# Memory norm and all key products of a hybrid encoder layer placed inside the GLA scan

## The diff under test

The memory norm's phase is gone. Its work stands in the GLA scan: the memory is loaded at the end of the phase before, the means come first, the variance at steps 0 and 1, scale and bias at steps 3 to 6. The keys' weight tiles are loaded into the memory that held the low parts of the tokens, all eight at once, and the 32 groups of key products stand in steps 7 to 15 of the scan and behind it. The two directions' scores share one PSUM bank, as do their answers, which frees two banks. The matmuls that only kept TensorE busy in the GLA scan are dropped. The RWKV scan holds no key products; it starts with the high and low parts of the GLA output, and it issues the loads of the value tiles and of the mixer's output weights at its first step instead of its seventh. In the last phase the second inner tile is split in four parts beside the attention's output, instead of behind the norm.

```diff
-            keep_busy(0, 10)
+            pe.wait_ge(mem_in, 16)
+            for k in range(KT):
+                norm.mean(pe, k)
             pe.wait_ge(consts_in, 16)
             turn(0)
             for s in range(OTHERS):
                 turn(s + 1)
                 take(s)
-                keep_busy(s, 1)
+                if s in VARIANCE_AT:
+                    at = VARIANCE_AT.index(s)
+                    norm.variance(pe, range(4 * at, 4 * at + 4))
+                if s > SCALE_AT[-1]:
+                    if s == SCALE_AT[-1] + 1:
+                        pe.wait_ge(norm.high, KT)
+                    memory_keys.products(pe, 2)
             for s in range(OTHERS, N):
                 score(s)
                 if s < N - 1:
                     take(s)
                     turn(s + 1)
+                memory_keys.products(pe, 3)
                 answer(s)
+                memory_keys.products(pe, 1)
+            memory_keys.products(pe, 2)
+            for half in range(2):
+                pe.wait_ge(o_squared, half + 1)
+                pe.matmul(sums(half), ones[:], o_sq[:, pair(half)].rearrange("p q t -> p (q t)"), start=True, stop=True).then_inc(o_summed, 1)
+            memory_keys.products(pe, KT * memory_keys.GROUPS)
...
@@ GLA scan, VectorE, before and in the loop
+            norm.set_eps(dve)
+            norm.centre(dve)
+            for q in range(4):
+                nc.vector.scalar_tensor_tensor(bonus[:, q], bonus[:, q], vec(LNX_B, q), gate[:, q], ALU.add, ALU.mult).then_inc(offset, 1)
...
             for s in range(N):
+                if s in SCALE_AT:
+                    for k in range(2 * SCALE_AT.index(s), 2 * SCALE_AT.index(s) + 2):
+                        norm.scale(dve, k)
...
@@ GLA scan, both directions in one bank
                     if own(s):
-                        pe.wait_ge(masked[d], own(s))
+                        for e in range(2):
+                            pe.wait_ge(masked[e], own(s))
...
@@ RWKV scan, TensorE
-            for x in range(memory.AT_START):
-                key_products(memory.group(x))
...
                 for level in range(1, 5):
-                    key_products(memory.turn(4 * n + level - 1))
                     raise_level(m, level)
...
@@ RWKV scan, SyncE
-                if 0 <= n < KT - memory.RAW:
-                    memory.load(sp, memory.RAW + n)
-                if n == PREFIX - 1:
-                    values.load(sp, range(KT - 2))
-                    start_mixer(sp)
+                if n == 0:
+                    start_next(sp)
...
@@ last phase, VectorE
-            first_part(0)
-            first_part(1)
+            first_part(0, 0)
+            first_part(0, 1)
             attended.add(dve, 4, resid, ALPHA)
-            first_part(2)
-            first_part(3)
-            for n in range(5, KT):
-                attended.add(dve, n, resid, ALPHA)
+            first_part(0, 2)
+            first_part(0, 3)
+            attended.add(dve, 5, resid, ALPHA)
+            first_part(1, 0)
+            first_part(1, 1)
+            attended.add(dve, 6, resid, ALPHA)
+            first_part(1, 2)
+            first_part(1, 3)
+            attended.add(dve, 7, resid, ALPHA)
             norm3.centre(dve)
             norm3.scale_and_split(dve, xh, xl)
-            split_in(1)
```

More of the change, by code:

```diff
@@ L894, in square, with variance @@
             self.nc.scalar.activation(self.squares[:, self.pair(p)], self.x[:, self.pair(p)], ACT.Square).then_inc(self.squared, 1)
-    def variance(self, pe):
-        for k in range(KT):
+    def variance(self, pe, ks=range(KT)):
+        for k in ks:
             if k % 2 == 0:
@@ L924, in scale_and_split @@
     def scale_and_split(self, dve, xh, xl):
+        self.scale(dve, 0)
         for k in range(KT):
[L926 to L929, removed]
+            if k + 1 < KT:
+                self.scale(dve, k + 1)
+            self.low_part(dve, k, xh, xl)
     def add_bias(self, engine, k, after=1.0):
@@ L1014, in add @@
         self.nc.vector.tensor_tensor(dest[:, n], dest[:, n], self.slot(n)[:, W:], ALU.add).then_inc(self.weights.emptied, 1)
[L1017 to L1091, removed]
@@ L1695, in _, with gla_in_phase @@
             add_bonus(3)
-def gla_in_phase(nc, a, xh, xl, acc, weights, kk_b_stored, stored, gate_low, place, keep, v, q, k_out, q_in, k_in, q_st, decay, decay_back):
+def gla_in_phase(nc, a, xh, xl, acc, mem, mem_in, weights, kk_b_stored, stored, gate_low, place, keep, v, q, k_out, q_in, k_in, q_st, decay, decay_back):
     with ExitStack() as ctx:
@@ L1879, in _, with gla_scan_phase @@
                     tt(arr[:, u], arr[:, u], q[:, u].unsqueeze(1).broadcast_to([P, 2, W]), ALU.mult)
-def gla_scan_phase(nc, a, xh, v, k_out, q_in, k_in, q_st, decay, decay_back, place, out, mem):
+def gla_scan_phase(nc, a, v, k_out, q_in, k_in, q_st, decay, decay_back, place, out, mem, mem_in, make_keys, ones, vecs, g, gate, bonus, squares):
     with ExitStack() as ctx:
@@ L1897, in gla_scan_phase @@
         bank = lambda d, i: ps[:, (4 * d + i) * BANK:(4 * d + i + 1) * BANK]
-        TURN, KV, S_AT, O_AT = range(4)
+        TURN, KV, S_AT, SPARE = range(4)
+        scores, answers = (lambda d: bank(0, S_AT)[:, 2 * d * C:2 * (d + 1) * C]), (lambda d: bank(1, S_AT)[:, 2 * d * P:2 * (d + 1) * P])
         each = lambda name: [m.sem(f"{name}{d}") for d in range(2)]
-        mem_in = m.sem("mem_in")
+        rstd, eps = m.sb("rstd", [P, MEM_T]), m.sb("eps", [P, 1])
+        o_sq = m.sb("o_sq", [P, 4, W])
+        norm = TokenNorm(nc, m, "mem", mem, MEM_T, squares, rstd[:], eps[:], ones, vecs, VEC["mem_ln_g"], VEC["mem_ln_b"],
+                         bank(0, SPARE)[:, 0:MEM_T], bank(1, SPARE)[:, 0:MEM_T], LN_EPS)
+        memory_keys = make_keys(m, [bank(d, SPARE) for d in range(2)])
+        o_squared, o_summed, o_logged, o_rooted, gated, offset = (
+            m.sem(n) for n in ("o_squared", "o_summed", "o_logged", "o_rooted", "gated", "offset"))
+        pair = lambda half: slice(2 * half, 2 * half + 2)
+        vec = lambda at, q: vecs[:, at + q:at + q + 1]
+        sums = lambda half: bank(half, TURN)[:, 0:2 * W]
+        VARIANCE_AT, DEVIATION_AT, SCALE_AT = (0, 1), 2, (3, 4, 5, 6)
         consts_in, zeroed, k_zeroed = m.sem("consts_in"), m.sem("zeroed"), m.sem("k_zeroed")
@@ L1949, in _ @@
         def _(pe):
[L1950 to L1955, removed]
             def turn(s):
@@ L1999, in answer @@
                     if own(s):
-                        pe.wait_ge(added[d], own(s))
+                        for e in range(2):
+                            pe.wait_ge(added[e], own(s))
                         pe.wait_ge(updated[d], 2 * nth(s, d))
@@ L2026, in _ @@
             act.wait_ge(k_zeroed, 2)
+            norm.square(act)
             for s in range(N):
+                if s == DEVIATION_AT:
+                    norm.deviation(act)
+                if s in SCALE_AT:
+                    for k in range(2 * SCALE_AT.index(s), 2 * SCALE_AT.index(s) + 2):
+                        act.wait_ge(norm.scaled, k + 1)
+                        nc.scalar.activation(mem[:, k], mem[:, k], ACT.Identity, bias=norm.b_of(k)).then_inc(norm.high, 1)
+                if s == OTHERS:
+                    memory_keys.empty(act, 0)
+                if s == N - 1:
+                    memory_keys.empty(act, 1)
                 if s >= OTHERS:
@@ L2043, in _ @@
                     nc.scalar.copy(kt_pair[d][:], bank(d, TURN)[:, 2 * P:4 * P].rearrange("p (q h e) -> p q h e", h=2, e=C)).then_inc(rows_k[d], 1)
+            for half in range(2):
+                act.wait_ge(added[0], OWN_CHUNKS)
+                act.wait_ge(added[1], OWN_CHUNKS)
+                nc.scalar.activation(o_sq[:, pair(half)], out[:, pair(half)], ACT.Square).then_inc(o_squared, 1)
+            for half in range(2):
+                act.wait_ge(o_summed, half + 1)
+                nc.scalar.activation(o_sq[:, pair(half)], sums(half).rearrange("p (q t) -> p q t", t=W), ACT.Ln, bias=eps[:],
+                                     scale=D / GLA_DV).then_inc(o_logged, 1)
+            for half in range(2):
+                act.wait_ge(o_logged, half + 1)
+                nc.scalar.activation(o_sq[:, pair(half)], o_sq[:, pair(half)], ACT.Exp, scale=-0.5).then_inc(o_rooted, 1)
+            memory_keys.empty(act, 2)
+            memory_keys.empty(act, 3)
         @block.vector
@@ L2059, in _ @@
             nc.vector.memset(out[:], 0.0).then_inc(cleared, 1)
+            norm.set_eps(dve)
+            norm.centre(dve)
+            for q in range(4):
+                nc.vector.scalar_tensor_tensor(bonus[:, q], bonus[:, q], vec(LNX_B, q), gate[:, q], ALU.add, ALU.mult).then_inc(offset, 1)
+            dve.wait_ge(offset, 4)
+            for q in range(4):
+                nc.vector.tensor_scalar(gate[:, q], gate[:, q], vec(LNX_G, q), None, ALU.mult).then_inc(offset, 1)
             dve.wait_ge(cleared, 4)
@@ L2086, in _ @@
                 for d in range(2):
```

(106 more changed lines are left out.)

61 lines of the change are left out of this document (35 added, 26 removed).

## The program it belongs to

```python
# the mixer, GLA half
o = _gla_chunked(q, k, v, la_f) + flip(_gla_chunked(flip(q), flip(k), flip(v), flip(la_b)))
o = o * lax.rsqrt(jnp.mean(jnp.square(o), axis=-1, keepdims=True) + LN_EPS)
o = o.reshape(B, T, GLA_WIDTH) * gla_norm_g * jax.nn.silu(g.astype(f32))
...
# the cross-attention's memory side, which depends on no token
m = _layer_norm(mem, mem_ln_g, mem_ln_b)
k, v = jnp.split(m @ w_kv, 2, axis=-1)
```

## Baseline

| what | us |
| --- | --- |
| median of 3 runs | 1610.08 (1603.99 to 1610.32) |
| the profiled execution's own time | 1606.51 |
| its span, slowest of 8 cores | 1604.7 (the others 1590.2 to 1602.2) |
| PE busy | 1469.6 (92%) |
| DVE busy | 1101.8 (69%) |
| ACT busy | 641.4 (40%) |
| POOL busy | 120.1 (7%) |

### Its profile

The page is one execution under the profiler, slowest core; times in us unless marked ns, Lnnn a source line. Parts: engine busy times, 40 slices in busy tenths (PEclk is TensorE's granted clock), DMA queues, the critical chain, the costliest instruction groups (busy, mean ns, idle before and its releaser), DMA issues. The chain is left out here.

```text
span 1604.7 us, 28849 instructions; the slowest of 8 cores (1590.2 to 1604.7 us)
## 1 busy us (share of the span) xinstructions
PE 1469.6 (92%) x11543; PEld 1274.1 (79%) x11543; DVE 1101.8 (69%) x1924; ACT 641.4 (40%) x1161; POOL 120.1 (7%) x246
## 2 busy tenths in 40 slices
PE   4999999999999999956999979868998889889997
PEld 3788888888888888836888779856887879779997
DVE  7877877877777777775777714464777657258874
ACT  5533323332332322273454423344555345245553
POOL 0000000000000000000000000414334302010000
PEclk9999999999999999987999999988999999989999
DMA  5121121121121111002134330023325053227760
GB/s 173 40 79 40 40 79 40 42 78 40 46 73 40 52 68 40 14 27 65 53 110 150 117 110 27 34 86 109 95 82 182 22 172 119 68 80 260 262 199 20
DMA packets 46407, 137.70 MB, mean 86 GB/s; under 512 B 3650, under 2 KB 24642, under 8 KB 39492
## 3 DMA queue, kind: packets, MB, share of 16 engines
q1 hardware_dynamic: 46276, 135.85, 25.7%
HBM read 124.53 MB, written 11.30 MB: 85 GB/s over the span
## 5 line engine op out<-in xcount | busy, mean ns | idle before, releaser
L470 DVE TENSOR_TENSOR main_acc<-main_acc,ffn_psum 128x512 f32<-128x512 f32 x352 | 228.7, 684 | 57.0 <-PE ffn_psum L268 57.0
L254 PE MATMUL ffn_psum<-x_x_h,ffn_w_h 128*128 128x512 f32 x616 | 242.0, 393 | 22.5 <-DVE x_x_l L474 19.5
L254 PE MATMUL ffn_psum<-x_x_l,ffn_w_h 128*128 128x512 f32 x616 | 240.7, 391 | 0.0
L254 PE MATMUL ffn_psum<-x_x_h,ffn_w_l 128*128 128x512 f32 x616 | 240.7, 391 | 0.0
L254 PEld LDWEIGHTS ffn_psum<-x_x_h,ffn_w_h 128*128 128x128 f32 x616 | 116.2, 189 | 50.4 <-DVE ffn_w_l L431 16.5
L268 PE MATMUL ffn_psum<-ffn_hid_h,ffn_wo_h 128*128 128x512 f32 x352 | 137.3, 390 | 1.5 <-DVE ffn_hid_l L513 1.1
L268 PE MATMUL ffn_psum<-ffn_hid_h,ffn_wo_l 128*128 128x512 f32 x352 | 137.0, 389 | 0.0
L268 PE MATMUL ffn_psum<-ffn_hid_l,ffn_wo_h 128*128 128x512 f32 x352 | 136.9, 389 | 0.0
L254 PEld LDWEIGHTS ffn_psum<-x_x_h,ffn_w_l 128*128 128x128 f32 x616 | 116.3, 189 | 24.4
L254 PEld LDWEIGHTS ffn_psum<-x_x_l,ffn_w_h 128*128 128x128 f32 x616 | 116.3, 189 | 23.9
L3069 PE MATMUL window_psum<-window_x,window_w_h 128*128 128x384 f32 x352 | 104.6, 370 | 6.1 <-DVE window_w_l L3175 3.5
(11 more groups left out here) (427 smaller groups left out, 3213.6 us busy)
## 6 DMA issues: line engine op xcount, KB each, us to landing
ffn_raw_in<-ffn_w_in_dram SPq DMA_DIRECT2D x22, 1024.0 KB, 5.4
x_raw<-mix_w_in_dram SPq DMA_DIRECT2D x27, 512.0 KB, 3.8
main_acc<-ffn_w_in_dram SPq DMA_DIRECT2D x12, 1024.0 KB, 6.4
ffn_raw_out<-ffn_w_out_dram SPq DMA_DIRECT2D x22, 512.0 KB, 3.7
window_second<-ffn_w_in_dram SPq DMA_DIRECT2D x10, 1024.0 KB, 6.7
rws_pack<-pack SPq DMA_DIRECT2D x19, 386.0 KB, 5.0
pack<-rin_pack SPq DMA_DIRECT2D x4, 1544.0 KB, 7.7
window_second<-ca_w_kv_dram SPq DMA_DIRECT2D x12, 512.0 KB, 7.3
```

The source lines that it names most:

```text
L254: mm = pe.matmul(out, w[:, i, k * P:(k + 1) * P], x[:, i, k], start=(start and k == 0 and j == 0), stop=(k == HALF_K - 1 and j == 2), skip ...
L470: tt(acc[:, o, cols], acc[:, o, cols], ps[:, at:at + HALF_T], ALU.add).then_inc(added, 1)
```

## Timing with the edit

Run time went up by 1.3%.

The changed kernel took 1635.16 us in the median beside 1609.12 us for the kernel before; the ratio of the compared runs is 1.0126, with a 95% interval of 1.0082 to 1.017. It is slower, by about 20 us.

What follows compares the result with a forecast made beforehand. The prediction took TensorE's matmuls to pace the RWKV scan and GpSimd the early GLA steps. Its terms, -17.7 - 19 - 2.5 + 28 = -11 us, gave 1599 us from 1610, range 1586 to 1610.

Steps and rivals of the forecast that it cites:

- Removing the norm's phase gives 17.7 us, and the tail of the scan costs 8.: Memory norm's own phase removed, 17.7 us saved; GLA scan's tail (squares, sums, Ln, Exp, multiply beside last eight groups) adds 8.
- Centring and scaling on VectorE cost some 5 us.: Early GLA scan steps, taken as paced by GpSimd with waits of 0.5 us: centring and scaling add some 5 us.
- The dropped filler gives back 4 us.: GLA scan: dropping the filler matmuls gives little back, 4 us, as GpSimd paces the early steps.
- Twelve groups of keys in six steps cost 10 us, twelve in the last three steps 9.: GLA scan: key products add 10 us in six steps and 9 us in the last three, less masking waits covered.
- The RWKV scan gives 19 us.: 28 key groups leave RWKV steps: four full steps give some 3.5 us each, start and lesser steps some 5 more.
- The second inner tile gives 2.5 us.: Last phase: of 3.5 us idle waiting for split weights before the second inner tile, 2.5 us is saved.
- The other side: Rival: groups fully lengthen GLA scan's engine chains, 36 us; RWKV gives only 11; end near 1615 us; no separate chance.

## Afterwards

### Why the prediction was wrong

The forecast was 11 us faster, 1599 us; the kernel became slower, 1635.16 us in the median and 1.0126 times the kernel before in the compared runs.

**The main cause is where the memory norm stands.** Inside the GLA scan it costs 21.8 us: with the norm left out and everything else of the change kept, the stretch from the last projection to the scan's last answer is 54.4 us instead of 76.2 on the six cores at full clock (56.4 us over all eight), and the kernel is 0.9933 times the kernel before (0.9862 to 1.0004). What dissolving the norm's own phase gave back, with the last key groups put in its place, is 8.4 us: the stretch from the scan's last answer to the RWKV scan's first matmul on its data fell from 25.9 to 17.5 us. ScalarE's bias on two memory blocks waits for VectorE's scaling, which waits for the state update of the step before, which waits for TensorE, which waits for copies that stand behind the bias in ScalarE's queue. Four steps of 1.2 us on average became steps of 3.96 to 5.0 us. With the bias alone moved one step later the scan was 9.6 us shorter and the kernel was at 1.0024 times the kernel before (0.998 to 1.0068), no longer slower beyond the measurement.

Point by point:

- *Removing the norm's phase gives 17.7 us, and the tail of the scan costs 8.* Together they should have given 9.7 us; the stretch behind the last answer became 8.4 us shorter. The sum was near. What the tail is bound by was not said: on every core the GLA output was done 6.0 us after the last answer, but the last key groups and their copy ended at 9.7 us, and the loads of the RWKV scan were issued only then. So 3.7 us of the tail are keys on the path.
- *Centring and scaling on VectorE cost some 5 us.* This is the step that failed. I counted VectorE's busy time and not the order in ScalarE's queue. From the projections' end to the update of step 2 took 20.3 us instead of 11.9 on core 0 (8.4 us more, mostly squares, and Ln and Exp that wait for the variance, ahead of the copies), and the next four steps some 13 us more. Left out, the norm gave 21.8 us.
- *The dropped filler gives back 4 us.* This term failed too. Without it TensorE's granted clock fell to 0.50, its level of 1.2 GHz, from 1040 to 1060 us. With five unused products a step put into the steps 2 to 6 it stayed at 1.00, and the scan was 3.1 us shorter, not longer.
- *Twelve groups of keys in six steps cost 10 us, twelve in the last three steps 9.* Too much: with these 24 groups moved behind the scan, the stretch to the last answer was 13.5 us shorter. 23 of them stand ahead of that answer, 20.5 us of work, so some 7 us of it had run under waits.
- *The RWKV scan gives 19 us.* It gave 10.9. The four full steps together fell from 81.1 to 71.4 us over the cores, 9.7 us where I had 14: taking the keys out uncovers waits, most of them for VectorE's transposes (in two such steps of core 4 TensorE stood idle for 4.2 us, beside 2.9 before). The start and the steps with fewer groups, 5 us in the forecast, gave nothing: the first two steps grew by 5.7 us (37.2 to 43.0), though they had lost ten groups. The loads of the value tiles and of the mixer's weights now fall there (DMA share 0.99 from 1140 to 1150 us on core 6), and the first step on own tokens, where they had been, fell by 6.2 us (26.7 to 20.5). TensorE's clock is 0.50 early in that scan; with unused products there, which lifted it to 0.67, 0.82 and 1.00 on the core looked at, the stretch took 201.7 us beside 200.8. These products are work of their own, so how the growth divides between the moved loads and the low clock stays open; the loads were not tried alone.
- *The second inner tile gives 2.5 us.* It gave 5.3. Before, TensorE had stood 3.5 us for the tile, and on core 0 its clock from 1435 to 1445 us was 0.67; after, the same work stands 10 us later in the trace, and the clock is 0.90 and 0.93 from 1435 to 1455 us. That the rest of the gain is faster matmuls behind the wait is argued from these clocks.
- *The other side.* The named rival was that scan steps are chains which the key groups lengthen fully, by 36 us, while the RWKV scan gives only 11, and it put the end near 1615 us. The RWKV scan gave 10.9 us, the GLA scan grew by 37.9 us, and the one compared run in which no pair of cores was held at a lower clock took 1616.12 us. The RWKV half was right. In the GLA half the number is luck: the keys cost 13.5 us there, and the norm closed the chain.

The sum over the cores is +17.5 us (-8.4 and +37.9 for scan and norm, -10.9, -5.3, and the rest). It includes some 4 us of two cores that were held at a granted clock of about 0.81 in the attention and the mixing, and the slowest core has more of that: without a held pair the changed kernel took 1616.12 us, with one 1633.87 and 1636.45. Whether the change makes such holds more frequent stays open. It was 2 of 3 compared runs, beside 3 of 15 and 1 of 7 of the kernel before, 3 of 8 with the bias later, 3 of 8 with filler in the GLA scan, 2 of 2 with filler in the RWKV scan, 3 of 6 without the norm, none of 2 with all keys behind the scan, and 4 of 4 with bias and filler together.

### What to carry to other kernels

Work moved into the gaps of another loop is paid by queue order, not by busy time: for each instruction put in, ask what it waits for, and whether a later instruction of the same queue is what that wait depends on. Where an element passes from one engine to another inside such a loop, let the second engine take it a step later if nothing needs its result before; here that gave 9.6 us. And price a phase that is to be dissolved by the stretch between its neighbours, since what stays there, waits and work alike, still has to be paid: here a phase of 17.7 us gave back 8.4, with key products put in its place.

### What the runs showed of the hardware

In the profiled execution of the changed kernel cores 6 and 7 were granted 0.81 in each 20 us stretch from 1340 to 1400 us, and their two stretches of attention and mixing took some 73 and 74 us beside 64.7 to 66.6 and 60.4 to 62.0 on the other six. In the kernel with the bias a step later and filler in both scans it was cores 2 and 3 together with 6 and 7, with means of 0.83 to 0.84 from 1420 to 1560 us beside 0.99 to 1.00, and the last phase took them 166 us instead of 154. The held pair differs from run to run.

The level is neither 1.2 nor 2.4 GHz. The Trainium skill, "TensorE: Matmul & The Clock Gate", section "Seeing it yourself", states that a peak-current limit takes the whole die to 13/16 of the clock. The level agrees with 0.81; the extent does not, as cores 4 and 5, of the same die as 6 and 7, had 0.98 from 1320 to 1460 us, and here the measurement decides.
